# Layer 0's halo vector kept in PSUM, and three pieces of side work moved in a two-layer retrieval kernel

**Trace summary.** The page is one execution under the profiler, slowest core; times in us unless marked ns, Lnnn a source line. Parts: engine busy times, 40 slices in busy tenths (PEclk is TensorE's granted clock), DMA queues, the critical chain, the costliest instruction groups (busy, mean ns, idle before and its releaser), DMA issues.

```text
span 879.4 us, 8221 instructions; the slowest of 8 cores (863.8 to 879.4 us)
## 1 busy us (share of the span) xinstructions
PE 562.8 (64%) x2851; PEld 224.3 (26%) x2851; DVE 494.5 (56%) x1105; ACT 221.8 (25%) x463; POOL 448.3 (51%) x448
## 2 busy tenths in 40 slices
PE   4799999976573344434444367879684555556656
PEld 1366975433230010000000023322342100101111
DVE  4746899577396767868675410020349555455442
ACT  4645875221201110120121031220322210202110
POOL 6312380047487657658756845652007755546560
PEclk9699889996786555555555589999796655555578
DMA  9998849989998999999999999995969999999995
GB/s 269 342 330 297 254 173 332 319 316 318 305 349 272 331 327 329 332 335 318 337 342 335 306 326 320 319 334 203 315 259 293 337 302 326 303 309 326 326 353 194
DMA packets 62258, 270.63 MB, mean 308 GB/s; under 512 B 7395, under 2 KB 7779, under 8 KB 58378
## 3 DMA queue, kind: packets, MB, share of 16 engines
q0 software_dynamic: 55856, 202.76, 70.4%
q1 hardware_dynamic: 6362, 67.36, 22.6%
HBM read 269.83 MB, written 0.26 MB: 307 GB/s over the span
## 4 chain that ended last, share of the span: by engine, by line
DMA 56%; PE 22%; POOL 10%; DVE 6%; issue 4%; ACT 1%; DVEq 0%; POOLq 0%; ACTq 0%
DMA arena<-in_u_table,arena 34%; DMA arena<-in_v_table,arena 14%; DMA raw<-in_v_table,arena 7%; POOL arena L469 5%; PE acc L1253 4%; PE bank L1219 4%; DVE arena L1005 3%; PE mid L1187 3%; PE acc L1407 3%; PE bank L1201 2%; POOL arena L479 2%; DMA arena<-in_v_bias 1%; PE bank L1524 1%; PE bank L1328 1%; POOL raw L479 1%
## 5 line engine op out<-in xcount | busy, mean ns | idle before, releaser
L469 POOL DMA_INDIRECT arena<-in_u_table,arena x192 | 195.2, 1017 | 251.1 <-DVE arena L953 115.6
L1407 PE MATMUL acc<-raw,arena 128*64 128x512 f32 x424 | 164.5, 871 | 132.1 <-DMA raw<-in_v_table,arena 122.7
L1005 DVE SCALAR_TENSOR_TENSOR arena<-arena,mid 128x1024 f32<-128x1024 f32 x128 | 156.1, 1219 | 128.1 <-DMA arena<-in_u_table,arena 125.2
L1407 PE MATMUL acc<-arena 128*64 128x512 f32 x344 | 136.0, 878 | 112.7 <-DMA arena<-in_v_table,arena 108.5
L479 POOL DMA_INDIRECT raw<-in_v_table,arena x106 | 103.9, 980 | 50.1 <-PE acc L1407 29.0
L676 ACT ACTIVATE arena<-arena 128x4 f32<-128x4 f32 x48 | 9.9, 207 | 407.1 <-DVE arena L1005 407.1
L479 POOL DMA_INDIRECT arena<-in_v_table,arena x86 | 88.4, 1027 | 31.3 <-issue 17.5
L743 DVE TENSOR_TENSOR wsp<-raw,wsp 128x2048 bf16<-128x2048 f32 x36 | 85.5, 2405 | 27.5 <-ACT wsp L510 27.5
L1005 DVE SCALAR_TENSOR_TENSOR arena<-arena,gain_b 128x1024 f32<-128x1024 f32 x64 | 78.3, 1223 | 40.2 <-DMA arena<-in_u_table,arena 39.6
L1407 PEld LDWEIGHTS acc<-raw,arena 128*64 128x64 f32 x424 | 32.3, 175 | 254.2 <-issue 185.0
L1407 PEld LDWEIGHTS acc<-arena 128*64 128x64 f32 x344 | 26.1, 177 | 208.9 <-issue 181.3
(11 more groups left out here) (272 smaller groups left out, 598.7 us busy)
## 6 DMA issues: line engine op xcount, KB each, us to landing
raw<-in_stream SPq DMA_DIRECT2D x25, 2048.0 KB, 12.1
wsp<-in_stream SPq DMA_DIRECT2D x5, 2048.0 KB, 18.5
arena<-in_u_table,arena POOLq DMA_INDIRECT x192, 16.8
raw<-in_stream SPq DMA_DIRECT2D x4, 512.0 KB, 10.9
raw<-in_v_table,arena POOLq DMA_INDIRECT x106, 21.7
arena<-in_v_table,arena POOLq DMA_INDIRECT x86, 20.9
xres<-in_x_main SPq DMA_DIRECT2D x1, 512.0 KB, 5.2
arena<-in_mix_main POOLq DMA_DIRECT2D x1, 512.0 KB, 12.6
```

The costliest lines, as they stand in the source:

```text
L469: pool.indirect_dma_start(u_rows[g % U_RING], None, u_tables[layer], bass.IndirectOffsetOnAxis(ap=expert[:, r, k:k + 1], axis=0)) \
L1005: nc.vector.scalar_tensor_tensor(u_rows[g % U_RING], u_rows[g % U_RING], 1.0, x_, ALU.mult, ALU.mult, accum_out=dots[:, r, k:k + 1]).then_ ...
L1407: mm = nc.tensor.matmul(acc_[OWN * half:OWN * half + OWN, :], diag[v % DIAGS], v_row(layer, v)[:, 512 * half:512 * half + 512], start=laye ...
```

**Starting point.**

| what | value |
|---|---|
| time, median of 3 runs | 876.93 us (874.03 to 879.41) |
| the profiled execution's own time, span of its slowest core | 881.17 us, 879.4 us |
| spans of the 8 cores | 863.8 to 879.4 us |
| busy share PE, DVE, ACT, POOL | 64%, 56%, 25%, 51% |
| DMA, mean over the span | 308 GB/s, 270.63 MB |
| chain that ended last | DMA 56%, PE 22%, POOL 10%, DVE 6%, issue 4% |
| one dot, input from `mid` (PSUM), and from `gain_b` (SBUF) | 1219 ns x128, 1223 ns x64 |

**Computes.**

```python
def peer_layer(h, w_query, keys_1, keys_2, expert_u, expert_v):
    xt = h.reshape(B * S, D)
    q = (xt @ w_query).reshape(B * S, PEER_HEADS, 2, PEER_HALF)
    s1, s2 = ...                      # q against keys_1 and keys_2
    ...                               # idx: top 16 of 128 * 128 experts a head, gate: softmax
    def token_block(args):
        xc, ic, gc = args
        u_sel = expert_u[ic]
        a = jax.nn.gelu(jnp.einsum('td,thkd->thk', xc, u_sel)) * gc
        v_sel = expert_v[ic]
        return jnp.einsum('thk,thkd->td', a, v_sel)

def reference(x, ...):
    for i in range(2):
        h = rmsnorm(x, mix_norm_g[i])
        x = x + (chunk_gmlp(h, ...) if i % 2 == 0 else window_sink_attention(h, ...))
        h = rmsnorm(x, ffn_norm_g[i])
        x = x + peer_layer(h, peer_w_query[i], peer_keys_1[i], peer_keys_2[i],
                           peer_expert_u[i], peer_expert_v[i])
    return x
```

**Patch.** The halo's vector for the dots is copied to `gain_b` as before and read there in the first halo turn. At the sixth value row (v = 5), when all queries of layer 0 have left banks 4 and 5, TensorE writes it into these banks again, now one tensor `pair`, and the later halo turns read it from there. The rotation tables (12 small GpSimd operations) move from before u row 32 to behind the gather of v row 70. The first output-weight chunk is released by the 124th value row instead of the 126th. The load of the last norm vector into `gain_b` moves behind the weight loads. The attention's mask rows wait for the new write.

```diff
@@ -104,7 +104,9 @@
 
         acc = ctx.enter_context(nc.psum_tensor("acc", [P, D], F32))
         mid = ctx.enter_context(nc.psum_tensor("mid", [P, D], F32))
-        pb = {i: ctx.enter_context(nc.psum_tensor(f"bank{i}", [P, 512], F32)) for i in range(4, 8)}
+        pair = ctx.enter_context(nc.psum_tensor("pair", [P, D], F32))
+        pb = {4: pair[:, 0:512], 5: pair[:, 512:1024]}
+        pb.update({i: ctx.enter_context(nc.psum_tensor(f"bank{i}", [P, 512], F32)) for i in range(6, 8)})
         accs = [acc[:, 0:512], acc[:, 512:1024]]
         mids = [mid[:, 0:512], mid[:, 512:1024]]
 
@@ -320,14 +322,11 @@
                         .then_inc(sem("attn_loaded"), 16)
                     sp.dma_start(bqkv[at, :], qkv_bias[z].partition_broadcast(OWN)).then_inc(sem("attn_loaded"), 16)
                     sp.dma_start(sink[at, :], sinks[z].partition_broadcast(OWN)).then_inc(sem("attn_loaded"), 16)
-                sp.wait_ge(sem("mid_ready"), 4)
+                sp.wait_ge(sem("mid_ready"), 6)
                 for r in range(2):
                     sp.dma_start(mask[HD * r:HD * r + 1, :], key_mask).then_inc(sem("mask_loaded"), 16)
                     sp.dma_start(out_row[OWN * r:OWN * r + 1, :], rows[1:2, 512 * r:512 * r + 512]) \
                         .then_inc(sem("mask_loaded"), 16)
-                sp.wait_ge(sem("dot_done0"), 2 * OWN_ROWS)
-                sp.dma_start(gain_b[:, :], peer_gain[1].partition_broadcast(P)).then_inc(sem("gain_loaded1"), 16)
-
             sp.dma_start(xres[:, :], x_main).then_inc(sem("x_loaded"), 16)
             sp.dma_start(xe, x_prev).then_inc(sem("xe_loaded"), 16)
             for c in range(NSPLIT):
@@ -355,14 +354,18 @@
             attention_constants()
             sp.wait_ge(sem("q_mm"), PH)
             sp.wait_ge(sem("score_mm"), PH)
-            sp.wait_ge(sem("row_added0"), TOPK * PH - 2)
+            sp.wait_ge(sem("row_added0"), TOPK * PH - 4)
             for i in (D_WO, D_WO + 1, D_Q1, D_Q1 + 1, D_Q1 + 3, D_Q1 + 2):
                 dst, loaded, _n = direct_place(i)
-                if i == D_Q1 + 3:
+                if i == D_WO + 1:
+                    sp.wait_ge(sem("row_added0"), TOPK * PH - 2)
+                elif i == D_Q1 + 3:
                     sp.wait_ge(sem("q_proj"), 2)
                 elif i == D_Q1 + 2:
                     sp.wait_ge(sem("kv_mm"), 4)
                 sp.dma_start(dst[:, :], stream[NSPLIT + i]).then_inc(loaded, 16)
+            sp.wait_ge(sem("dot_done0"), 2 * OWN_ROWS)
+            sp.dma_start(gain_b[:, :], peer_gain[1].partition_broadcast(P)).then_inc(sem("gain_loaded1"), 16)
             sp.wait_ge(sem("out_ready"), 1)
             for half in range(2):
                 sp.dma_start(out[:, 512 * half:512 * half + 512], x2c[OWN * half:OWN * half + OWN, :]) \
@@ -482,14 +485,14 @@
 
                 v = 0
                 for at in range(TOPK * rounds):
-                    if layer == 0 and at == 2 * TOPK:
-                        rotation_tables()
                     gather_u(at // TOPK, at % TOPK)
                     while v < OWN_ROWS and (value_due(v) if layer == 0 else v + BEHIND) <= at:
                         gather_v(v)
                         v += 1
                 for later in range(v, TOPK * rounds):
                     gather_v(later)
+                    if layer == 0 and later == OWN_ROWS + 6:
+                        rotation_tables()
 
             pool.wait_ge(sem("gmlp_out"), 2)
             gathers(0)
@@ -993,7 +996,9 @@
                 first_route(layer)
                 peer_mid(layer)
                 for r in range(rounds):
-                    x_ = gain_b[:, :] if layer == 0 and group_of(r) else mid[:, :]
+                    x_ = mid[:, :]
+                    if layer == 0 and group_of(r):
+                        x_ = gain_b[:, :] if r == HALO_TURNS[0] else pair[:, :]
                     for k in range(TOPK):
                         g = r * TOPK + k
                         before = (ROUNDS[0] * TOPK // U_RING) * layer
@@ -1001,6 +1006,8 @@
                             dve.wait_ge(sem("mid_ready"), 2)
                         elif layer == 0 and g == HALO_AT:
                             dve.wait_ge(sem("halo_mid"), 2)
+                        elif layer == 0 and g == HALO_TURNS[1] * TOPK:
+                            dve.wait_ge(sem("mid_ready"), 6)
                         dve.wait_ge(sem(f"u_loaded{g % U_RING}"), 16 * (before + g // U_RING + 1))
                         nc.vector.scalar_tensor_tensor(u_rows[g % U_RING], u_rows[g % U_RING], 1.0, x_, ALU.mult, ALU.mult,
                                                        accum_out=dots[:, r, k:k + 1]).then_inc(sem("dot_done" + n), 1)
@@ -1380,7 +1387,7 @@
                     pe.wait_ge(sem("xn0_ready"), 1)
                     twin_mid(0, mids)
                     pe.wait_ge(sem("q_ready"), 2)
-                    twin_mid(1, [pb[4][:, :], pb[5][:, :]])
+                    twin_mid(1, [pb[4], pb[5]])
 
             def later_query(layer, v):
 
@@ -1391,6 +1398,9 @@
                         query(layer, r)
                         if v == 0:
                             score(layer, r)
+                if layer == 0 and v == 5:
+                    pe.wait_ge(sem("q_ready"), PH)
+                    twin_mid(1, [pb[4], pb[5]])
                 if layer == 0 and v in (8, 16, 24, 32):
                     score(0, 3 + v // 8)
 
```

More of the change, by code:

```diff
@@ L623, in own_attention @@
                     act.wait_ge(sem("x1_own"), 1)
-                    nc.scalar.activation(pb[5][:, :], x1c, ACT.Square, accum_out=ss[:, 6:7]).then_inc(sem("ss_ready"), 1)
+                    nc.scalar.activation(pb[5], x1c, ACT.Square, accum_out=ss[:, 6:7]).then_inc(sem("ss_ready"), 1)
                 elif v == 84:
@@ L641, in own_attention @@
                     act.wait_ge(sem("q_tr"), 1)
-                    nc.scalar.copy(qk_T[:, 0:4, :].rearrange("p b t -> p (b t)"), pb[4][:, :]).then_inc(sem("q_T"), 1)
+                    nc.scalar.copy(qk_T[:, 0:4, :].rearrange("p b t -> p (b t)"), pb[4]).then_inc(sem("q_T"), 1)
                     act.wait_ge(sem("k_tr"), 1)
@@ L650, in halo_mid @@
                 for half in range(2):
-                    nc.scalar.copy(gain_b[:, 512 * half:512 * half + 512], pb[4 + half][:, :]).then_inc(sem("halo_mid"), 1)
+                    nc.scalar.copy(gain_b[:, 512 * half:512 * half + 512], pb[4 + half]).then_inc(sem("halo_mid"), 1)
             def expert_weights(layer):
@@ L714, in attention @@
                     act.wait_ge(sem("prob_tr"), r + 1)
-                    nc.scalar.copy(prob_T[:, r, :, :].rearrange("p b t -> p (b t)"), pb[4 + r][:, :]) \
+                    nc.scalar.copy(prob_T[:, r, :, :].rearrange("p b t -> p (b t)"), pb[4 + r]) \
                         .then_inc(sem("prob_T"), 1)
@@ L761, in first_norm @@
                 dve.wait_ge(sem("hT_tr"), 3)
-                nc.vector.tensor_tensor(heTf, pb[4][:, :].rearrange("p (k t) -> p k t", k=KT),
+                nc.vector.tensor_tensor(heTf, pb[4].rearrange("p (k t) -> p k t", k=KT),
                                         gain_tiles(0, 0, KT, OWN), ALU.mult).then_inc(sem("hTf_ready"), 1)
@@ L851, in x0_transposed @@
                     nc.vector.tensor_tensor(x_[:, 4 * half:4 * half + 4, :],
-                                            pb[4 + half][:, :].rearrange("p (k t) -> p k t", k=4),
+                                            pb[4 + half].rearrange("p (k t) -> p k t", k=4),
                                             gain_tiles(1, 4 * half, 4, P), ALU.mult).then_inc(sem("x0_T"), 1)
@@ L860, in folded_transposed @@
                     last = nc.vector.tensor_tensor(
-                        x1T[:, g, :, z, :], pb[4][:, :].rearrange("p (b z t) -> p b z t", b=4, z=2)[:, :, z, :],
+                        x1T[:, g, :, z, :], pb[4].rearrange("p (b z t) -> p b z t", b=4, z=2)[:, :, z, :],
                         gain[:, :, z].unsqueeze(2).broadcast_to([P, 4, OWN]), ALU.mult)
```

**Effect.** Change in run time: -0.84%.

The changed kernel takes 870.59 us (median of 15 runs, 868.14 to 884.16), the kernel before 879.36 us in 15 runs beside it (873.56 to 895.32). The ratio is 0.9916, with a 95% interval of 0.9894 to 0.9938: between 5.5 and 9.3 us less, 7.4 us in the middle. The profiled execution took 869.02 us; its cores span 853.1 to 867.3 us, where those before spanned 863.8 to 879.4 us.

What follows compares the result with a forecast made beforehand. Transfers were taken to bound the kernel where the change acts (DMA share about 1.00 over layer 0's retrieval). 876.9 - 2.9 (tables) - 1.5 (norm vector) = 872.5 us, between 867.5 and 878.5, with chance 0.83 for within 1%.

Steps and rivals of the forecast that it cites:

- the zeros: Output weights two rows sooner and the halo's vector in PSUM: 0 each; the two extra products lie off the path.
- The tables, forecast 2.9 us: Amid layer 0's u rows: tables hold GpSimd 5.43 us, DMA share then falls to 0.85 and 0.58; moving them saves 2.9 us.
- the same pause: GpSimd's 5.43 us for the tables, expected unchanged beside the halo's value rows but covered by up to 14 transfers under way.
- The norm vector, forecast 1.5 us: Its 512 KB, loaded while the DMA share is full, cost 1.5 us at 346 GB/s; behind the weights they meet an emptied queue.
- The output weights, forecast 0: Two rows sooner starts them about 2 us earlier, but the products with them began without a wait: 0 gained.
- The vector in PSUM, forecast 0: Halo dots: 1223 ns from SBUF against 1219 ns with own vector in PSUM, and VectorE waits for transfers anyway: 0.
- The way to the other side: The tables' pause opens a hole of its whole 5.43 us among the value rows, ending at 877.9 us.

**Why the prediction was right, and where its reasons were off.**

The forecast was 872.5 us, within 867.5 and 878.5, from two gains: 2.9 us for the rotation tables and 1.5 us for the norm vector. Measured were 870.59 us and a gain of 7.4 us (5.5 to 9.3). The direction and the two pieces of work that pay held, and so did the zeros as far as could be measured; the sum of 4.4 us was too small, and one step of the reason given for the tables was off. That 872.5 us came within 2 us of the measured time was partly luck: it was counted from 876.9 us, the median of three runs, where 15 runs gave 879.36 us for the same kernel. From that base the same sum gives 875.0 us.

**The main cause** of the shorter time is that two pieces of side work left a stage whose length is set by transfers: GpSimd's pause for the rotation tables, up to 7.6 us on a core, no longer opens a hole in the gathers (idle DMA time there 3.8 us a core before, 0.5 us after), and the norm vector's slow packets (2.1 us a core) no longer take the DMA engines' time there. With the tables and the loads moved and the halo's vector left in SBUF the kernel was already at a ratio of 0.9933 (0.9897 to 0.9969), against 0.9916 for the whole change. Taken alone, each move is too small for the metric (0.9996 for the tables, 0.9988 for the loads, both intervals holding 1); in the mean span of the 8 cores the tables gave 2.2 us and the loads 2.7 us, each with a standard error of 0.6, the two together 5.0 us, and the whole change 6.8 us.

**The tables, forecast 2.9 us.** The size held. Four kernels with the tables before u row 32 took 330.0 us from the first u gather to the own rows' hand-over, three with them at value row 70 took 326.7 us: 3.3 us less. Idle DMA time in the part of it where they had stood fell from a mean of 3.4 to 0.4 us. The forecast read one core; the cores differ widely (2.9 us lost on core 5, 7.0 us on core 1), and core 5 happened to lie near the mean.

The reason given was that the same pause would be covered by up to 14 transfers under way. "The same pause" was off: from the first operation's start to the last's it was 3.3 to 7.4 us before u row 32, and 2.3 to 4.4 us at value row 70. It went with VectorE. Dots that read both operands from SBUF filled 0.82 to 0.89 of the pause's time on the 13 cores where it was 6.4 us or more, 0.37 to 0.54 on the 5 where it was 3.6 us or less, and none of it in the changed kernel, where it was 2.3 us on all 8 cores.

The fuller cover was there as forecast. Gathers issued and not yet moved, counted by their packets, came to 5.4 to 8.5 at the pause's start at value row 70, and to 2.2 to 7.4 before u row 32. The holes of 5 to 8 us stood only on the 13 cores that had both pauses of 6.4 us or more and no more than 3.1 gathers outstanding. At nearly the same pause, 4.3 to 4.8 us, the idle time was 2.0 us on average on the 4 cores with 3.9 to 5.3 gathers outstanding, 0.7 us on the 7 with 5.5 to 7.3, and 0.2 us at most on 3 cores at the new place with 5.9 to 7.7. So a shorter pause and a fuller queue both go with the missing hole. Which of them counts for more isn't shown, since an equal pause at both places was not tried.

**The norm vector, forecast 1.5 us.** This is the term that was mis-sized. It was worked out as 512 KB at the stage's 346 GB/s, as if a broadcast of one 4 KB row cost what gathered rows cost. In the kernel before its packets took 263 ns where those of the gathers took 199 ns, so it cost 2.1 us a core, 1.4 on the cheapest. The stage of the halo's value rows fell by more, from 102.8 us (mean of three kernels with the loads as before) to 99.8 us (mean of four with them moved). Of these 3.0 us, 2.1 are the vector's packets; the other 0.9 us stay open, since the vector and the output weights were never moved separately and the marks of single executions scatter by half a microsecond.

**The output weights, forecast 0.** It held for the path that was argued: from the halo rows' hand-over to layer 1's vector three kernels took 44.7 us on average with the chunk released at row 126, and four took 44.7 us with it at row 124. An earlier load of data that nobody waits for gave nothing there.

**The vector in PSUM, forecast 0.** Alone it gave a ratio of 1.0025 (0.9991 to 1.0060). The halo's dots were as fast from PSUM (1218 ns) as from SBUF (1223 ns). What the forecast left out is that GpSimd gains: its mean u issue fell from 1017 to 968 ns. That was worth nothing where the DMA share is full, and the idle time before those issues grew by 25 us instead. In company with both other moves it may give 1.6 us of mean span (864.4 to 862.8 us, standard errors 0.4 each, from separate sets of runs); alone, and with either of the others, it gave nothing or cost 0.8 us. Whether this remainder is real was not settled, and it is what separates the 6.8 us of the whole change from the 5.0 us that the tables and loads gave together.

**The way to the other side**, that the tables' pause would open a hole of its whole length among the value rows, did not come: the idle time behind the pause was 0.4 us at most on any of 24 cores.

**What to carry to other kernels.**

Where gathers issued by GpSimd bound a stage, look for other work on GpSimd in it and read the DMA share of short windows right behind it, on several cores: pauses under 4 us, with 5 or more gathers outstanding, cost 0.4 us at most here, and those over 6 us, with 3 outstanding, nearly their whole length. So put such work where many gathers are outstanding, and where VectorE doesn't read two operands from SBUF all the time, since the length of the pause went with that too. Small loads with a late use belong behind the stage, and a load that broadcasts one row is sized by its own packets' time, not by its bytes. Issues made faster on an engine that waits for the transfers only lengthened that wait (by 25 us over the u gathers, with the vector alone in PSUM).

**What the runs showed of the hardware.**

The same 12 GpSimd operations (128 x 32 each) took 2.6 us together beside dots with one operand in PSUM (2.3 us from first to last start on all 8 cores), and up to 7.6 us beside dots that read both operands from SBUF. Over all cores of the kernel before, issues of indirect transfers took 0.95 us on average where no dot or only dots with one operand in PSUM ran beside them, and 1.26 us, at most 2.0 us, beside dots with both operands in SBUF. The Trainium skill's page "SBUF — State Buffer", section "Who interferes with whom", says that "A DVE instruction with two SBUF inputs contends with a GpSimd instruction that reads SBUF". The trace agrees for the tables (2.6 us from first start to end on core 5 of the changed kernel, 7.6 us on core 3 with the tables put back before u row 32).

A transfer in which all packets read one 4 KB row cost 159 to 372 ns a packet by core and kernel, and packets of gathered rows of the same size 196 to 201 ns (means from 200 to 500 us). The slow cases were found on some cores only, in the full stage and behind the weights alike (159 against 335 ns in one execution of the changed kernel), so it isn't the load of the own core's engines alone. What sets it was not tried.
